# Products of the sample's keys and query move from DVE to GpSimd, and the first sum moves one channel later

## The edit

GpSimd multiplies both halves of the keys, in four instructions of 128x512, right after it has issued the loads of this turn's keys and values; it waits there for the keys and the query to land. DVE makes only the two sums: the first half's in the sequence's channel 2 instead of 1, the second half's in channel 3 as before.

```diff
-        def dve_sscore(E, b, part):
-            mt = part // 2
-            E.wait_ge(f"s_q{b % 2}", (b, 1)); E.wait_ge(f"s_kc{mt}", b)
-            if b >= 4:
-                E.wait_ge("s_pm", b // 4 - 1)
-            if part % 2 == 0:
+        def pool_sproduct(E, b):
+            for mt in range(2):
+                E.wait_ge(f"s_q{b % 2}", (b, 1)); E.wait_ge(f"s_kc{mt}", b)
                 for n in range(2):
                     k = Kc[:, mt * D + n * 512: mt * D + (n + 1) * 512]
                     E.e.tensor_tensor(out=k, in0=k, in1=QB[b % 2][n], op=ALU.mult).then_inc(*K.to("s_pr", (b, mt * 2 + n)))
+
+        def dve_sscore(E, b, part):
+            if part < 2:
                 return
+            mt = part % 2
             E.wait_ge("s_pr", (b, mt * 2 + 1))
+            if b >= 4:
+                E.wait_ge("s_pm", b // 4 - 1)
             E.e.tensor_reduce(out=SCs[:, b % 4 * 8 + mt * 4: b % 4 * 8 + mt * 4 + 4], in_=Kc[:, mt * D:(mt + 1) * D].rearrange("p (h d) -> p h d", d=XHD), axis=AXX,
                               op=ALU.add).then_inc(*K.to("s_red", (b, mt)))
...
                         io_keys(E, keys[n])
                     if values:
                         io_values(E, values[n])
+                    if keys:
+                        pool_sproduct(E, keys[n])
                 io_x_post(E, blk)
```

More of the change, by code:

```diff
@@ L125 @@
                      ("s_prep_pe", "s_tr s_egm"), ("s_mix_pe", "s_a s_k s_b s_o"), ("s_mix_dve", "s_sr s_sg"),
-                     ("s_mix_act", "s_srp s_sgp s_srb s_sgb s_or s_og"), ("s_xattn_pe", "s_ov"), ("s_xattn_dve", "s_pr s_red s_rd s_ox"),
+                     ("s_mix_act", "s_srp s_sgp s_srb s_sgb s_or s_og"), ("s_xattn_pe", "s_ov"), ("s_xattn_dve", "s_red s_rd s_ox"),
                      ("s_xattn_act", "s_vcb s_pm"),
```

## The computation

```python
def cross_attn(h, mk, mv, w_xq, w_xo):
    b, t, _ = h.shape
    q = (h @ w_xq).reshape(b, t, X_HEADS, X_HD).astype(jnp.float32)
    s = jnp.einsum('bthd,bmhd->bhtm', q, mk.astype(jnp.float32)) * (X_HD ** -0.5)
    p = jax.nn.softmax(s, axis=-1)
    o = jnp.einsum('bhtm,bmhd->bthd', p, mv.astype(jnp.float32)).reshape(b, t, D_MODEL)
    return o @ w_xo
...
# sample group: t = 1, 4 heads of 256, 256 memory tokens, mk and mv are cache_mem_k and cache_mem_v
```

## Where the time went without the edit

| | |
|---|---|
| median of 3 runs | 2767.6 us (2764.78 to 2775.21) |
| profiled execution | 2778.86 us, span of its slowest core 2777.3 us |
| spans of the 8 cores | 2730.3 to 2777.3 us |
| busy: PE, DVE, ACT, POOL | 76%, 59%, 48%, 6% |
| key loads (XF<-cmk), 512 KB each | 32, median 7.4 us from issue to landing |
| value loads (WA<-cmv), 256 KB each | 32, median 6.6 us from issue to landing |
| key products on DVE (L1058), 128x512 | 64, median 683 ns |
| key sums on DVE (L1061), 128x1024 | 32, median 1212 ns |
| DVE busy in 1201 to 1258 us (block 3, qkv) | 50.63 us of 57 |
| DVE busy in 1498 to 1555 us (block 4, qkv) | 41.42 us of 57 |

### Its profile

The page is one execution under the profiler, slowest core; times in us unless marked ns, Lnnn a source line. Parts: engine busy times, 40 slices in busy tenths (PEclk is TensorE's granted clock), DMA queues, the critical chain, the costliest instruction groups (busy, mean ns, idle before and its releaser), DMA issues.

```text
span 2777.3 us, 58159 instructions; the slowest of 8 cores (2730.3 to 2777.3 us)
## 1 busy us (share of the span) xinstructions
PE 2108.5 (76%) x19527; PEld 1714.6 (62%) x19585; DVE 1643.9 (59%) x3432; ACT 1346.3 (48%) x3176; POOL 157.2 (6%) x296
## 2 busy tenths in 40 slices
PE   4756454677577978877888788878887888878887
PEld 3545343555466767665766577656765676767666
DVE  2424464655546666677667675767657766666632
ACT  2334554445532665356534654466436652765231
POOL 1100000000000000000001000110001000100000
PEclk9877676788889999999999899989999999999999
DMA  9996899489976625684569545873678356825744
GB/s 182 210 220 159 176 178 232 125 196 220 159 183 222 227 91 190 221 283 129 183 203 312 187 143 173 283 256 102 199 255 276 107 188 227 279 96 183 233 143 174
DMA packets 147662, 541.98 MB, mean 195 GB/s; under 512 B 19200, under 2 KB 21456, under 8 KB 146496
## 3 DMA queue, kind: packets, MB, share of 16 engines
q1 hardware_dynamic: 117920, 413.11, 45.8%
q0 software_dynamic: 29456, 125.14, 21.8%
HBM read 541.78 MB, written 75.83 MB: 222 GB/s over the span
## 4 chain that ended last, share of the span: by engine, by line
PE 34%; DVE 19%; DMA 19%; ACT 13%; issue 12%; DVEq 1%; SPq 0%; ACTq 0%; POOL 0%; POOLq 0%
PE PS L461 16%; DMA wslot<-scr 6%; PE PS L2191 4%; PE PS L470 4%; DVE tmpA_p L1390 3%; DMA wslot<-w_in 2%; DMA scr<-wslot 2%; DMA WA_p<-cmv 2%; DVE hnT_p L443 2%; ACT xn_p L417 1%; DVE WA_p L1745 1%; PE PS L1666 1%; DMA mkp<-OG_p 1%; PE PS L1667 1%; ACT WA_p L1790 1%
## 5 line engine op out<-in xcount | busy, mean ns | idle before, releaser
L461 PE MATMUL PS<-hnT_p,wslot 128*128 128x256 bf16 x7424 | 939.4, 284 | 204.3 <-DMA wslot<-scr 61.5
L461 PEld LDWEIGHTS PS<-hnT_p,wslot 128*128 128x128 bf16 x7424 | 735.4, 102 | 350.1 <-issue 241.9
L1390 DVE SCALAR_TENSOR_TENSOR tmpA_p<-CIN_p,CF,tmpA_p 128x256 f32<-128x256 f32 x576 | 273.2, 483 | 199.7 <-ACT CIN_p L1325 157.3
L2316 DVE TENSOR_TENSOR FA_p<-tmpA_p,PS 128x256 bf16<-128x256 f32 x176 | 73.6, 418 | 174.1 <-PE PS L461 94.7
L2191 PE MATMUL PS<-wslot,FA_p 128*128 128x256 bf16 x1408 | 168.1, 273 | 8.4 <-DMA wslot<-scr 7.7
L1666 PE MATMUL PS<-WA_p,WB_p 128*128 128x128 bf16 (+1 forms) x512 | 104.9, 263 | 71.8 <-DVE WA_p L1745 28.1
L2191 PEld LDWEIGHTS PS<-wslot,FA_p 128*128 128x128 bf16 x1408 | 133.8, 98 | 25.8 <-issue 11.5
L470 PE MATMUL PS<-wslot,FA_p 128*128 128x256 bf16 x1024 | 122.0, 273 | 13.3 <-DVE FA_p L2043 9.7
L480 PE MATMUL PS<-still,CB 128*128 128x512 bf16 x370 | 102.7, 416 | 32.6 <-ACT CIN_p L1325 15.3
L1797 ACT ACTIVATE N_p<-PS 128x512 bf16<-128x512 f32 x96 | 57.1, 595 | 136.6 <-PE PS L1681 83.1
L1324 ACT ACTIVATE tmpA_p<-PS,CF 128x256 f32<-128x256 f32 x192 | 89.0, 464 | 62.6 <-PE PS L461 62.0
(11 more groups left out here) (444 smaller groups left out, 4312.4 us busy)
## 6 DMA issues: line engine op xcount, KB each, us to landing
wslot<-scr SPq DMA_DIRECT2D x652, 512.0 KB, 5.1
wslot<-w_in POOLq DMA_DIRECT2D x36, 512.0 KB, 15.1
scr<-wslot SPq DMA_DIRECT2D x36, 512.0 KB, 12.8
XF_p<-cmk POOLq DMA_DIRECT2D x32, 512.0 KB, 7.4
wslot<-scr SPq DMA_DIRECT2D x32, 384.0 KB, 5.7
XF_p<-xp POOLq DMA_DIRECT2D x8, 1024.0 KB, 6.8
yp<-XF_p POOLq DMA_DIRECT2D x8, 1024.0 KB, 7.5
WA_p<-cmv POOLq DMA_DIRECT2D x32, 256.0 KB, 6.6
```

Source lines behind the costliest of these rows:

```text
L461: ins = E.e.matmul(pb(b, ntok), lhsT=wv(t, k, ncols, j * 128, 128), rhs=src[:, k * ntok:(k + 1) * ntok], start=(k == 0), stop=(k == nk - 1))
L1390: E.e.scalar_tensor_tensor(out=CACC[r][:], in0=CIN[cc % 8][:, i:i + TB], scalar=cw[:, i * 24 + cc:i * 24 + cc + 1], in1=CACC[r][:], op0=AL ...
L2316: E.e.tensor_tensor(out=P.FA[:, c * P.tb:(c + 1) * P.tb], in0=P.tmpA[c % 4][:], in1=pb(K.bank(key), P.tb), op=ALU.mult).then_inc(*K.to("ff ...
```

## Forecast, written ahead of the run

DVE was taken to pace block 3's qkv, a loop through the value load blocks 4 to 6; -7 us (first sequences), -5 us (block 3) and +9 us (value loads) were summed to -3 us, 2765 us, range 2748 to 2788.

## On the chip

New time over old: 1.0052, so slower.

The changed kernel is slower by half a percent: 2786.85 us median against 2779.09 us for the kernel before beside it, ratio 1.0052 with a 95% interval of 1.0029 to 1.0074 (the medians also hold runs in which one die was slower, the ratio leaves them out). In a second measurement it came out the same, 1.005 (1.0017 to 1.0082). That is about +14 us, where -3 us was forecast.

The account below looks back on a forecast made before the run.

Parts of the forecast that it names:

- the conflict: GpSimd products and DVE's two-input convolution steps exclude each other: 87 us of holds, about +25 us net, 2793 us; slower 0.22.
- Block 3: -5 us forecast: Block 3's qkv part, where DVE sets the pace: -1 us for three sequences and -2.5 for the first.
- a new loop through GpSimd: Block 3's qkv: issue, key load, two GpSimd products, sum; estimated near 13 us against 14 now, limiting the gain.
- The first sequence of a block: -2.5 us each forecast: Blocks 4 to 6: only a block's first sequence gains, at most 1.28 + 1.21 = 2.5 us; three blocks, -7 us.
- the value load grows: Blocks 4 to 6: first half's keys loaded a channel later lengthen the looped value load about 1 us, nine times: +9 us.
- -7: Blocks 4 to 6: the gain of the first sequences, at most 2.5 us in each of three blocks.

## Looking back

### Why the prediction was wrong

The prediction was 2765 us, 3 us faster, within half a percent; the range held the measured 2786.85 us, the direction did not. The kernel got slower, by 0.52%.

**The main cause.** A GpSimd product, which reads SBUF, and a DVE instruction with two inputs in SBUF wait for each other. Without the products DVE was busy 1606.7 us (GpSimd fills in their place); with the products on GpSimd it was busy 1646.1 us, no less than the 1643.9 of the kernel before. So about 39 us came back as waiting inside its other instructions, and none of the relief was left. The 576 convolution steps went from a mean of 483 to 536 ns, one of them from 0.48 to 5.21 us while four products ran. The strongest evidence is the pair of kernels that differ in the reads: with the query loads issued early in both, the one with the products took 1.0053 (1.0021 to 1.0085) of the kernel before. The one in which two GpSimd fills stand for each product, so that the products are left out, took 0.9967 (0.9943 to 0.9992). And the kernel before with GpSimd multiplies added, its products and sums left on DVE, took 1.0098 (1.006 to 1.0137); there no sum waited for GpSimd, and the second value load for which ScalarE waits in a block took 8.73 us, 9.18 before. By the Trainium skill, "SBUF — State Buffer", section "Who interferes with whom", such a pair shares one read interface and the later one waits for the whole of the earlier. The traces agree: a two-input step on DVE grew to 1.2 us or more where a multiply of PSUM and one SBUF tile kept its 0.41 us, and beside fills of 0.52 us no step took more than 0.49 us. They show more than that: a waiting DVE instruction can sit through four GpSimd instructions that follow each other closely.

**The step that failed: the conflict was a rival and not a term.** The prediction named it as the strongest way to slower and put +25 us and a chance of 0.22 on it, while the sum had DVE relieved at no price. For the time of the GpSimd products it had 87 us (its own factors, 16 x 4 x 1.4, make 90), and 84.9 us were measured (21.9 + 21.5 + 20.9 + 20.6). About 39 us of waiting showed on DVE, and the kernel lost some 14 us. A rival that needs only that both engines be busy at once should have been in the sum wherever DVE sets the pace.

**Block 3: -5 us forecast, +1 measured.** The prediction had DVE set the pace of that qkv part, with its steps, products and sums as most of the chain. In the rows that it names they are 45.8% of the window, with PE at 24.2%; that DVE's relief shortens the part is shown by the runs with fills. It should have gained from the products' leaving. It took 58.8 and 58.6 us in two executions, 57.4 before. The waits took the gain: with two fills for each product it took 53.8 us, and 51.8 us with the query loads early as well, 5.6 less than before and the size of the forecast gain. The bound that the prediction feared, a new loop through GpSimd, was not it: on sixteen cores, in two executions, DVE's sums waited four times for a product, at most 3.0 us. With two fills they waited 2 to 6 us a core, and the part gained all the same. Only when GpSimd was given 1.57 us of fills per product did they wait 8 to 12 us a core, and the part took 59.0 us.

**The first sequence of a block: -2.5 us each forecast, no gain measured.** Inside the qkv part the time from its start to this sequence's second sum went from 11.06 to 9.76 us, 1.3 us less and not 2.5; the prediction's "at most" was used as the value. With the first sum back in its old channel it was 8.65 us, so the later sum cost 1.1 us of the gain. Then the products don't just leave the qkv part, they land in the stage ahead of it. That is the rotation of the projection, where DVE's instructions also have two SBUF inputs and PE waits for them: 0.29 us became 1.18 us, 0.43 became 1.23, and PE stood 2.09 us. PE's waits for the rotation went from 1.9 us a core to 8.8 and 8.9 over the four stages ahead of blocks 3 to 6, and to 2.5 with fills. The four stages together took 9.5 and 6.7 us longer in two executions; with fills 1.6 (two for each product) and 1.3 (three). The stage ahead of block 7, which has no keys, did not change. The prediction did not ask what runs on DVE at the time when the products run.

**Blocks 4 to 6: the value load grows, by the forecast amount and for another reason.** The prediction added +9 us for a longer value load, 1 us nine times. ScalarE waited 42.3 and 42.1 us a core for value loads in these blocks, 33.2 before, so +9 us is what came; a load that it waits for took 9.08 us from issue to use, 7.92 before. The reason given was wrong, so the agreement is luck. The first half's keys loaded a channel later do little: with that alone, the second value load for which ScalarE waits in a block took 9.51 us, 9.18 before, 10.73 with the whole change. Most of the growth goes with the query loads, which wait behind GpSimd's products: issued ahead of them, the load is back at 9.43 us. The three qkv parts together took 4.8 us more, where -7 and +9 had made +2; with the early query loads they took 1.5 us less than that, and the kernel as a whole nothing. So this is the smaller cause. How its few microseconds split between loads and waits of DVE was not separated.

**What stays open.** GpSimd's time has a price too: with three fills for each product, which read nothing, the kernel took 1.0051 (1.0019 to 1.0083), the same as the whole change beside it, 1.005. It lost its time by sums that waited for the fills and by a value load of 12.21 us. It had neither long steps nor longer stages between the qkv parts. With two fills for each product and the query loads late it took 1.0016 (0.998 to 1.0053), not clearly apart from either. The fills of the kernel at 0.9967 (2 x 0.52 us) are shorter than the products (1.33 us). In its partner with the products no sum waited for a product on any of the eight cores, so a shorter product would not have started a sum earlier there; but it would have freed GpSimd earlier for its loads. Fills of the products' length with early query loads were not run, so the 0.0086 between the two is not shown to be the reads' alone.

### What to carry to other kernels

In this kernel, elementwise work moved from DVE to GpSimd was not taken off DVE, as both read SBUF: 37 us of busy time left it and 39 came back as waits. Count every DVE instruction with two SBUF inputs that runs at the same time, in the neighbouring stages too, and put the wait in the sum, not in the tail. In these traces such waits are busy time, so compare the mean and the largest duration of the same instructions before and after. An engine that both computes and issues loads can hold back the loads behind its arithmetic (here a value load of 9.18 us became 10.73); issue what the next turn needs first.

### What the runs showed that was not expected

- One DVE step of 0.48 us took 5.21 us, through four GpSimd products of 1.25 to 1.28 us; elsewhere the two took turns, with steps of 1.3 to 1.5 us and products of 1.45 us.
- A GpSimd product of 128x512 f32 took 1.26 us alone, DVE's 0.683 us; a GpSimd fill of the same piece 0.52 us, with no effect on DVE's steps.
- Issuing two query loads earlier brought a value load from 10.75 to 9.43 us and left the kernel's time as it was.
- With multiplies on GpSimd beside the kernel before, the value load did not grow (8.73 us, 9.18 before), though the query loads wait behind them there too.
